# Projecting five key-side matrices chunk by chunk of the depth

**Profiler page.** How to read it: one execution, slowest core, us unless ns; L and a number is a source line. 1 busy time by engine, 2 the same in 40 slices (tenths; PEclk the granted TensorE clock), 3 DMA queues, 4 the chain that set the end, 5 groups by cost and what they waited for, 6 DMA issues and landing times.

```text
span 313.5 us, 4301 instructions; the slowest of 8 cores (308.4 to 313.5 us)
## 1 busy us (share of the span) xinstructions
PE 185.0 (59%) x1524; PEld 95.8 (31%) x1524; DVE 178.2 (57%) x520; ACT 104.6 (33%) x259; POOL 112.4 (36%) x99
## 2 busy tenths in 40 slices
PE   7799999999997883814840654046332424233250
PEld 6578898455544550401310110001000000000010
DVE  1775570057379845687389878957435454535620
ACT  2767063249324531211360331063212142211210
POOL 0100404415045047422250686076545453355000
PEclk9798899999997996765995555555555555555555
DMA  6999999989997989999999999999999999999950
GB/s 176 290 321 330 341 334 312 336 289 347 326 349 231 291 281 312 331 348 340 337 338 337 344 326 330 344 327 321 343 331 344 332 344 335 338 328 335 315 195 17
DMA packets 15317, 97.53 MB, mean 311 GB/s; under 512 B 1712, under 2 KB 2240, under 8 KB 6464
## 3 DMA queue, kind: packets, MB, share of 16 engines
q0 software_dynamic: 9824, 67.12, 64.3%
q1 hardware_dynamic: 5472, 30.14, 29.7%
HBM read 96.99 MB, written 0.26 MB: 310 GB/s over the span
## 4 chain that ended last, share of the span: by engine, by line
DMA 39%; PE 37%; DVE 10%; ACT 4%; issue 4%; POOL 3%; SPq 1%; POOLq 0%; ACTq 0%; DVEq 0%
DMA wo<-in_uv,expert 28%; DMA wo<-in_uv,tail 6%; PE ps L594 5%; PE ps L640 4%; DMA v_rows<-in_uv,expert 3%; PE ps L376 3%; PE ps L368 3%; PE ps L377 3%; PE ps L484 2%; DMA r<-in_xT 2%; DVE wo L1190 2%; PE ps L491 2%; PE ps L401 2%; PE ps L627 2%; PE ps L448 2%
## 5 line engine op out<-in xcount | busy, mean ns | idle before, releaser
L640 PE MATMUL ps<-v_rows,rstd_b 128*32 128x256 f32 x304 | 37.0, 575 | 60.1 <-ACT rstd_b L845 59.5
L960 POOL DMA_INDIRECT v_rows<-in_uv,expert x36 | 44.2, 1229 | 58.9 <-PE ps L640 44.8
L1190 DVE CUSTOM_DVE_ANT_0 v_rows<-v_rows,r 128x1024 f32<-128x1024 f32 x38 | 46.5, 1222 | 24.3 <-DMA v_rows<-in_uv,expert 24.3
L640 PE MATMUL ps<-wo,rstd_b 128*32 128x256 f32 x208 | 26.8, 606 | 51.3 <-ACT rstd_b L845 50.2
L840 ACT ACTIVATE act_out<-act_in,stat 128x1 f32<-128x1 f32 x64 | 18.9, 295 | 112.5 <-DVE act_in L1190 112.5
L960 POOL DMA_INDIRECT wo<-in_uv,expert x24 | 32.6, 1358 | 35.7 <-PE ps L640 32.2
L1190 DVE CUSTOM_DVE_ANT_0 wo<-wo,r 128x1024 f32<-128x1024 f32 x26 | 31.8, 1222 | 15.1 <-DMA wo<-in_uv,expert 15.1
L640 PEld LDWEIGHTS ps<-v_rows,rstd_b 128*32 128x32 f32 x304 | 7.6, 132 | 86.7 <-ACT rstd_b L845 84.7
L1202 DVE SCALAR_TENSOR_TENSOR wgt<-act_out,rgsum,gate 128x1 f32<-128x1 f32 x64 | 14.0, 219 | 31.4 <-ACT act_out L840 31.3
L845 ACT ACTIVATE rstd_b<-own,wgt 128x32 f32<-128x32 f32 x64 | 20.6, 321 | 20.4 <-DVE wgt L1202 20.4
L640 PEld LDWEIGHTS ps<-wo,rstd_b 128*32 128x32 f32 x208 | 5.2, 136 | 72.4 <-ACT rstd_b L845 68.2
(11 more groups left out here) (183 smaller groups left out, 338.2 us busy)
## 6 DMA issues: line engine op xcount, KB each, us to landing
r<-in_wq SPq DMA_DIRECT2D x4, 2048.0 KB, 21.1
r<-in_w_q SPq DMA_DIRECT2D x8, 512.0 KB, 13.1
r<-in_w SPq DMA_DIRECT2D x2, 2048.0 KB, 16.7
wo<-in_w_out SPq DMA_DIRECT2D x1, 4096.0 KB, 18.3
r<-in_xT SPq DMA_DIRECT2D x8, 256.0 KB, 7.3
k_raw<-in_w_k SPq DMA_DIRECT2D x3, 512.0 KB, 8.9
r<-in_w_v SPq DMA_DIRECT2D x1, 1376.0 KB, 15.1
keys<-in_keys SPq DMA_DIRECT2D x1, 1024.0 KB, 17.1
```

The source lines that it names most:

```text
L640: mm = pe.matmul(ps[c * WT:(c + 1) * WT, MIX_BANK[wave], 0:QUARTER], spread[:, n % 4, :], v_part(n)[:, c * QUARTER:(c + 1) * QUARTER], sta ...
L960: pool.indirect_dma_start(rows, None, table, bass.IndirectOffsetOnAxis(ap=at, axis=0)).then_inc(got, 16)
L1190: dve.tensor_tensor_reduce(u_part(n), u_part(n), h_reps[n // (TILES // 2)], 1.0, 0.0, ALU.mult, ALU.add, act_in[:, n:n + 1]).then_inc(S["d ...
```

**Starting point.**

- Time, median of 3 runs: 314.99 us (313.64 to 315.77)
- Profiled execution: time, and span of its slowest core: 315.25 us, 313.5 us
- Spans of the 8 cores: 308.4 to 313.5 us
- TensorE matmuls busy: 185.0 us (59%)
- VectorE / ScalarE / GpSimd busy: 178.2 / 104.6 / 112.4 us
- Bytes moved by DMA, mean rate: 97.53 MB, 311 GB/s
- Chain that ended last, largest shares: DMA 39%, TensorE 37%, VectorE 10%

**Computes.**

```python
def reference(x, ln1_g, w_in, ...):
    a = rms_norm(h, ln1_g[l])
    proj = a @ w_in[l]
    q_n, kc, vc, kss, vss, kw, vw, gt, q_s, k_s, v_s = jnp.split(proj, split_idx, axis=-1)
    o_n = nsa_attention(q_n, kc, vc, kss, vss, kw, vw, gt, ...)   # compressed, selected and windowed branches
    o_s = swa_attention(q_s, k_s, v_s, swa_sinks[l], swa_slopes)  # window of 128 tokens, with sinks
    h = h + jnp.concatenate([o_n, o_s], axis=-1) @ w_out[l]
    h = h + peer_ffn(rms_norm(h, ln2_g[l]), ...)   # 8 heads, 16 of 16384 experts each, for every token
    return rms_norm(h, lnf_g)
```

**Change tried.** The weights of all five matrices are laid out by chunk (128 rows of 640 columns) and loaded chunk by chunk, each just ahead of its chunk of x. TensorE takes one chunk after the other and adds, for each, 15 products into five open banks. The split weights sit in a ring of three chunks, and the landed ones in eight buffers, so that no load waits. The squares are computed in between, the sum over the tokens stands between the seventh and the eighth chunk, and on VectorE the low part of the value weights (`v_lo`) now stands ahead of the mean (`ms`).

```diff
@@ -61,7 +61,8 @@
 FEW, LATER = 8, (0, 1, 2, 3, 8, 4, 5, 6, 7)
 
 KC, VC, KS, KW, KSW = range(5)
-RAW_SLOT = {KC: 0, VC: 1, KS: 2, KW: 1, KSW: 0}
+KINDS = 5
+K_RING = 3
 
 
 SMALL = {"ident": P, "gain1": KD, "gain2T": KD, "pe": 2 * LP}
...
@@ -209,8 +210,8 @@
     with ExitStack() as first:
         sb1 = lambda name, shape, dt=F32R: first.enter_context(nc.sbuf_tensor(name, shape, dt))
         x_hi, x_lo = sb1("x_hi", [P, KD, SEQ]), sb1("x_lo", [P, KD, SEQ])
-        k_hi, k_lo = sb1("k_hi", [P, 2, KD, P]), sb1("k_lo", [P, 2, KD, P])
-        k_landed = sb1("k_raw", [P, 2, KD, P], F32)
+        k_hi, k_lo = sb1("k_hi", [P, K_RING, KINDS, P]), sb1("k_lo", [P, K_RING, KINDS, P])
+        k_landed = sb1("k_raw", [P, 3, KINDS * P], F32)
         v_hi, v_lo = sb1("v_hi", [P, KD, V_COLS]), sb1("v_lo", [P, KD, V_COLS])
     wo = sb("wo", [P, KD, D])
     gains = sb("gains", [P, 2, QUARTER])
...
@@ -226,7 +227,9 @@
     vals_flat = vals[:, :, :].rearrange("p t c -> p (t c)")
     zeros = vals_flat[:, 0:P]
     probsT = v_rows[:, 8:10, :].rearrange("p a b -> p (a b)").rearrange("p (s c q) -> p s c q", s=4, c=TT)
-    k_raw = [k_landed[:, 0], k_landed[:, 1], t_n[:, :, :].rearrange("p s (k c) -> p (s k) c", c=P)]
+    k_raw = [k_landed[:, k] for k in range(3)] + [part(r1, KD * SEQ + D + SEQ + i * KINDS * P, KINDS * P) for i in range(4)]
+    k_raw += [t_n[:, :, :].rearrange("p s c -> p (s c)")[:, 0:KINDS * P]]
+    k_raw = [a.rearrange("p (n c) -> p n c", n=KINDS) for a in k_raw]
     slots = [wo[:, 2 * i:2 * i + 2, :].rearrange("p k c -> p (k c)") for i in range(4)]
     slots += [v_rows[:, 2 * i:2 * i + 2, :].rearrange("p k c -> p (k c)") for i in range(5)]
     u_part = lambda n: slots[slot_of(n)][:, 0:D]
...
@@ -303,26 +306,13 @@
             def load(dst, src, s):
                 sp.dma_start(dst, src).then_inc(s, 16)
 
-            def load_k(n):
-                load(k_raw[RAW_SLOT[n]], w["w_k"][n].rearrange("p (k c) -> p k c", k=KD), k_in[n])
-
-            def load_kc(a):
-                cols = slice(a * KD // 2, (a + 1) * KD // 2)
-                load(k_raw[RAW_SLOT[KC]][:, cols], w["w_k"][KC].rearrange("p (k c) -> p k c", k=KD)[:, cols], kc_in[a])
-
-            load_kc(0)
-            load(small[:, :], w["small"], small_in)
-            load(xT[:, 0, :], w["xT"][0], xT_in[0])
-            load_kc(1)
-            for k in range(1, KD):
+            for k in range(KD):
+                load(k_raw[k], w["w_k"][k].rearrange("p (n c) -> p n c", n=KINDS), k_in[k])
+                if k == 0:
+                    load(small[:, :], w["small"], small_in)
                 load(xT[:, k, :], w["xT"][k], xT_in[k])
-            load_k(VC)
-            load_k(KS)
             load(own[:, :], w["own"], own_in)
             load(v_raw, w["w_v"].rearrange("p (k c) -> p k c", k=KD), v_in)
-            sp.wait_ge(S["k_low"], VC)
-            load_k(KW)
-            load_k(KSW)
             for k in range(KD):
                 load(w_q[:, k, :], w["w_q"][k], q_in[k])
             sp.wait_ge(S["x_low"], KD)
...
@@ -332,7 +322,7 @@
             load(w1[:, w1_half(0)], w["w1"][0].rearrange("p (l v c) -> p l v c", v=2, l=LP // 2), w1_in[0])
             sp.wait_ge(S["rstd_spread"], 1)
             load(w1[:, w1_half(1)], w["w1"][1].rearrange("p (l v c) -> p l v c", v=2, l=LP // 2), w1_in[1])
-            sp.wait_ge(S["projected"], 5)
+            sp.wait_ge(S["projected"], KD)
             load(tabs, w["tabs"], tabs_in)
             load(w2[:, :, :, :], w["w2"].rearrange("p (v h c) -> p v h c", v=2, h=2), w2_in)
             load(keys[:, :, :, :], w["keys"].rearrange("p (h c n) -> p h c n", h=2 * PAIRS, c=2), keys_in)
...
@@ -352,30 +342,22 @@
 
         @block.tensor
         def _(pe):
-            def project_k(n):
-
-                width = SWA_KEYS if n == KSW else SEQ
-                cols = slice(SEQ - width, SEQ)
-                dst = ps[:, K_BANK[n], 0:width]
-                behind = 1 if n == KC else KD
-                if n > KC:
-                    pe.wait_ge(S["k_high"], n)
-                for k in range(KD + behind):
-                    if k < KD:
-                        if n == KC:
-                            pe.wait_ge(S["x_high"], k + 1)
-                            pe.wait_ge(S["kc_high"], k // (KD // 2) + 1)
-                        pe.matmul(dst, k_hi[:, n % 2, k, :], x_hi[:, k, cols], start=(k == 0), stop=False)
-                    b = k - behind
-                    if b == 0 and n > KC:
-                        pe.wait_ge(S["k_low"], n)
-                    if b >= 0:
-                        if n == KC:
-                            pe.wait_ge(S["x_low"], b + 1)
-                            pe.wait_ge(S["kc_low"], b // (KD // 2) + 1)
-                        pe.matmul(dst, k_hi[:, n % 2, b, :], x_lo[:, b, cols], start=False, stop=False)
-                        mm = pe.matmul(dst, k_lo[:, n % 2, b, :], x_hi[:, b, cols], start=False, stop=(b == KD - 1))
-                mm.then_inc(S["projected"], 1)
+            def project_k(k):
+
+                def products(weights, x, start, stop):
+                    for n in range(KINDS):
+                        width = SWA_KEYS if n == KSW else SEQ
+                        mm = pe.matmul(ps[:, K_BANK[n], 0:width], weights[:, k % K_RING, n, :], x[:, k, SEQ - width:],
+                                       start=start, stop=stop)
+                    return mm
+
+                pe.wait_ge(S["k_high"], k + 1)
+                pe.wait_ge(S["x_high"], k + 1)
+                products(k_hi, x_hi, k == 0, False)
+                pe.wait_ge(S["k_low"], k + 1)
+                products(k_lo, x_hi, False, False)
+                pe.wait_ge(S["x_low"], k + 1)
+                products(k_hi, x_lo, False, k == KD - 1).then_inc(S["projected"], 1)
 
             def project_v(t):
 
...
@@ -454,16 +436,15 @@
             pe.wait_ge(S["zeroed"], 1)
             for _ in range(WARM_UPS):
                 pe.matmul(ps[:, SPREAD_BANK, 0:P], zeros, zeros, start=True, stop=True)
-            for n in (KC, VC, KS):
-                project_k(n)
+            for k in range(KD - 1):
+                project_k(k)
 
             pe.wait_ge(own_in, 16)
             pe.wait_ge(S["squares_added"], KD - 1)
             for t in range(TT):
                 mm = pe.matmul(ps[:, SPREAD_BANK, t:t + 1], square_sum[:, t * P:(t + 1) * P], ones[:, 0:1], start=True, stop=True)
             mm.then_inc(S["squares_summed"], 1)
-            project_k(KW)
-            project_k(KSW)
+            project_k(KD - 1)
 
             pe.wait_ge(S["diagonal"], 1)
             pe.matmul(bank(SPREAD_BANK), ones, diag_r, start=True, stop=True).then_inc(S["rstd_spread"], 1)
...
@@ -708,16 +689,21 @@
 
         @block.scalar
         def _(act):
-            def split_k(n):
-                act.wait_ge(k_in[n], 16)
-                if n >= 2:
-                    act.wait_ge(S["projected"], n - 1)
-                act.copy(k_hi[:, n % 2], k_raw[RAW_SLOT[n]]).then_inc(S["k_high"], 1)
+            def split(k):
+                act.wait_ge(k_in[k], 16)
+                if k >= K_RING:
+                    act.wait_ge(S["projected"], k - K_RING + 1)
+                act.copy(k_hi[:, k % K_RING], k_raw[k]).then_inc(S["k_high"], 1)
+                if k == 0:
+                    act.wait_ge(small_in, 16)
+                act.wait_ge(xT_in[k], 16)
+                act.activation(x_hi[:, k, :], xT[:, k, :], ACT.Copy, scale=gain1[:, k:k + 1]).then_inc(S["x_high"], 1)
 
             def square(k):
 
                 if k >= 2:
                     act.wait_ge(S["squares_added"], max(1, k - 2))
+                act.wait_ge(xT_in[k], 16)
                 act.activation(squares[:, k % 2, :], xT[:, k, :], ACT.Square).then_inc(S["squared"], 1)
 
             def exponentials(n):
...
@@ -740,22 +726,18 @@
                 act.copy(probsT[:, n % 4, 0:c, :], turned_ps(n)[:, 0:c, :]).then_inc(S["pT_kept"], 1)
 
             for k in range(KD):
-                if k < 2:
-                    half_kc = slice(k * KD // 2, (k + 1) * KD // 2)
-                    act.wait_ge(kc_in[k], 16)
-                    act.copy(k_hi[:, 0, half_kc], k_raw[RAW_SLOT[KC]][:, half_kc]).then_inc(S["kc_high"], 1)
-                if k == 0:
-                    act.wait_ge(small_in, 16)
-                act.wait_ge(xT_in[k], 16)
-                act.activation(x_hi[:, k, :], xT[:, k, :], ACT.Copy, scale=gain1[:, k:k + 1]).then_inc(S["x_high"], 1)
-            split_k(VC)
-            split_k(KS)
-            for k in range(KD):
-                square(k)
-            split_k(KW)
+                split(k)
+                if k == 4:
+                    square(0)
+                    square(1)
+                if k == 5:
+                    square(2)
+                    square(3)
+                if k == 6:
+                    for kk in range(4, KD):
+                        square(kk)
             act.wait_ge(v_in, 16)
```

(67 more changed lines are left out.)

**Effect.** Slower: a run takes 2.2% more time than it did.

The changed kernel took 321.85 us (median of 5 executions, 321.37 to 323.60), the kernel before 315.77 us (median of 5, 313.64 to 326.12). The ratio is 1.0225, with a 95% interval of 1.0174 to 1.0275. That lies outside the range of 313.0 to 317.2 us. The ratio leaves out executions in which one die was clearly slower than the other, and the two of the changed kernel that stay in it (321.49 and 323.60 us) had slow cores on both dies.

The account below looks back on a forecast made before the run. TensorE was taken to bound the kernel up to the root's spread, the DMA later. TensorE's 1 to 1.5 us gain was lost waiting for the root, the spread 0.4 us later, the rest unchanged: 315.3 us, range 313.0 to 317.2.

Parts of the forecast that it names:

- a stage at full clock: Key-product stage: mean served at once, TensorE at full clock, spread 2.5 us earlier, 312.5 us; faster by over 1%: 0.06.
- TensorE would be 1 to 1.5 us ahead: Key products: 15 per chunk fill the slow start's gaps, so the last ends at about 38.4 us instead of 39.6.
- the spread would then wait for the root until 40.1 us: End of the key-product stage: the spread comes 0.4 us later than before, TensorE's gain turning into a wait.
- The sum of squares: Ahead of the root: one chunk follows it instead of two matrices, 15 products or about 3.4 us; ends about 35.0.
- the chain from there to the diagonal: From the end of the sum to the diagonal: 4.9 us as before, so the diagonal is ready at 39.9.
- VectorE's subtraction of the value weights: Low part of the value weights, 3.02 us, now ahead of the mean: ends near 35.4, adds some 0.3 us.
- the rest would be unchanged and a shift partly taken up: Behind the spread: the rest of the kernel unchanged, full DMA queues taking up part of any shift.

**Why the prediction was wrong.**

**The main cause.** The measured loss is a matter of TensorE's clock. Its granted clock can fall to 0.81 for a pair of cores (0 and 1, 2 and 3, ...) and stay there until about 120 us, and the slowest core is the metric. Such a pair, and each of its cores, is called capped here. In the profiled execution of the changed kernel the pair with the long stretch ended at 318.0 and 319.7 us, the pair without it at 307.0 and 311.6. From the spread of the root to the first gather of experts the slowest core needed 64.5 us and the fastest 56.1; behind it the DMA was at nine tenths or more on both, and the 8.5 us were never made up. The new order of the products has no part in this price: the kernel before, in an execution with all its pairs capped, needed 64.5 us on every core too, and 55.7 to 56.3 at full clock. On each of two chips on which both kernels were run again, the change made the capped stretch more frequent: 16 of 24 pairs against 13 of 44 on one, 17 of 24 against 15 of 124 on another. One capped pair of four is enough, so the share counts steeply: at 33 of 48 pairs of the changed kernel, an estimate for independent pairs is (15/48)^4, so 1% of executions without a capped pair, and all 17 of the changed kernel had one; at 15 of 124 the same estimate gives 60%, and 18 of 31 had none. In the measured comparison four of the five executions of the kernel before took 313.6 to 316.7 us and the fifth 326.1, while all five of the changed one had a capped pair and took 321.4 to 323.6.

**What the prediction said of the clock.** It took the granted clock as it stood in the trace: below full for a while in this stage (0.81 from 23 to 29 us), full speed behind it. It named a stage at full clock as the way to be faster, and had no term for a clock that stays low through the rest. That is the step that failed. Such a stretch costs 8.8 us between the spread and the first gather (64.5 against 55.7). The short one in the trace of before (on one core 0.81 from 23 to 29 us, 1.00 again from 36) was a sign that the clock could fall here.

**That TensorE would be 1 to 1.5 us ahead.** The direction was right, and the size was too small. The last key product was to end at about 38.4 us; the spread behind it stood at 34.3 to 36.4 us on the eight cores, against 37.8 to 40.2 before. Part of this is clock: in another execution of the kernel before, with none of its cores at 0.81 in this stage, it stood at 36.3 to 38.0.

**That the spread would then wait for the root until 40.1 us, so that nothing is gained.** Wrong in its times. The sum of squares was to end at about 35.0 us, the chain from there to the diagonal was priced at 4.9 us, as before, so that the diagonal would be ready at 39.9, and some 0.3 us were added for VectorE's subtraction of the value weights, which was to end near 35.4. The sum ended at 29.7 to 32.9 us, the chain took 2.1 to 4.8 us, the subtraction ended at 32.3 to 33.8, and the diagonal was ready at 34.3 to 35.8. A wait there was, on the five cores that were ahead: the spread waited 0.18 to 1.67 us for the diagonal, while on the other three it came with the last product. The chain had changed in two ways. The root took 1.02 us instead of 3.67 on all eight cores; but the mean now stood behind the subtraction of 3.02 us, and where the sum ended early it waited for it: on core 1 from 29.7 to 32.25 us. The 3.67 us were no price of the root. In another execution of the kernel before, it took 1.02 us on the core where it began before that subtraction, and 3.67 on one where it began within it. The trace from which the prediction was made had it too: on its core 3 the root began 0.88 us ahead of the subtraction. Timeline:

```profile
28.66 1.02 POOL L924 TENSOR_TENSOR rstd<-ms,half 128x4 f32<-128x4 f32 x1 [13.85 <-DVE ms L1228]
29.54 3.02 DVE L1230 TENSOR_TENSOR v_lo<-r,v_hi 128x2752 fp32r<-128x2752 f32 x1 [1.03 <-ACT v_hi L757]
```

By moving that subtraction ahead of the mean, the change took the collision away. The Trainium skill, SBUF — State Buffer, section "Who interferes with whom", states that a VectorE instruction with two SBUF inputs contends with a GpSimd instruction that reads SBUF; by that rule the trace agrees, 3.67 against 1.02 us.

**That the rest would be unchanged and a shift partly taken up.** Both held at equal clock, one among the capped cores and one among the others. Capped cores kept the stage's gain nearly whole: their medians are 320.0 and 319.7 us on two chips against 322.8 and 323.2, about 3 us. Uncapped cores did not: 311.4 and 312.5 us against 311.2 on both. Of ten such cores of the changed kernel in three traces the median spread came at 35.4 us and the median first gather at 93.3; of the eight cores of the kernel before in an execution at full clock, 37.2 and 93.2. TensorE came so early that it had to wait 0.31 to 2.75 us for the query weights of the experts, still on their way through a full DMA. Timelines of core 7 of the changed kernel, the worst, and of core 6 of the kernel before, the 64 matmuls with these weights:

```profile
85.23 6.36 PE L575 MATMUL ps<-r 128*32 128x256 f32 x64 [2.54 <-DMA r<-in_wq]
```

```profile
85.05 3.66 PE L594 MATMUL ps<-r 128*32 128x256 f32 x64
```

Core 7 waited 2.54 us, and then ran the 64 matmuls in 6.36 us instead of 3.66. Its window says why:

```profile
85.00:91.00 6.00, 5.77 (x59) 3.15 (x62) 2.52 (x11) 0.07 (x1) 0.00 (x0) 0.52 0.98 339
```

The granted clock was 0.52, near the lower of its two levels, 1.2 GHz, after TensorE had stood idle. What the early spread had won there was gone at 91 us. Core 6 of the same execution waited 0.31 us only and kept its gain.

**What stays open.** Which part of the change makes the capped stretch more frequent is not settled. A start without a gap is not needed for it: with a later start, 39 of 40 pairs were capped. More warm-ups in the kernel before gave 20 of 40 against 51 of 96 without, though they left gaps of up to 4.97 us. Pushing the narrow products behind the wide ones gave 38 of 40. With the three products of one matrix in a row it was 28 of 48, on a chip where the kernel before had 82 of 140. So of the three variants of the changed kernel only the one that gave up the rotation over the banks had the share of before. That favours the order of the products, but the change itself was not tried on that chip, and elsewhere it had 33 of 48. Pauses behind each chunk gave 8 of 20 pairs, against 16 of 24 of the changed kernel on that chip, which is too few to tell. That denser work of TensorE brings the cap on is argued, not shown. How often the cap came also differs widely by chip for one and the same kernel (59%, 30% and 12% of pairs), so a comparison of a few executions has that chance in its verdict: on the chip with 30%, the changed kernel had the lower median, 323.60 against 325.44 us.

**What to carry to other kernels.**

When a trace shows TensorE's granted clock at 0.81 even for a short stretch of an 8-core kernel, price that level for all that follows, and count by core how often it comes; look at spans and clocks of every core before explaining a median. Here the new front won 2 to 3 us, and the lower clock that came more often with it costs 8.8 us in the stages behind. Where a stage is won, look for the transfer that the earlier engine will run into. A duration in a trace may hold a collision: ask what else ran in that moment before carrying it over to another order, and look at the same instruction on the other cores.

**What the runs showed of the hardware.**

- The granted clock has a third level beside 1.00 and 0.50: 0.81, for both cores of a pair. In one execution cores 4 and 5 had it from 12 us on, while cores 6 and 7 stood at 1.00 from 29 to 72 us. The Trainium skill, TensorE: Matmul & The Clock Gate, section "Seeing it yourself", tells of a limiter that takes a whole die to 13/16 of the clock and holds it while the load lasts. The level agrees (0.81), the extent doesn't: here it went by pairs within a die. Nor did it always hold with the load: before, it ended on core 6 ahead of 36 us with TensorE busy throughout.
- From the spread of the root to the first gather of experts a core at 0.81 takes 64.5 us, in the changed kernel and in the kernel before alike, and one at full clock 55.7 us in the kernel before.
- A four-column root on GpSimd takes 1.02 us when it begins outside, and 3.67 us when it begins within VectorE's subtraction of 2752 columns.
- After a wait of 2.54 us of TensorE the 64 matmuls behind it took 6.36 us instead of 3.66, at a granted clock of 0.52. After a wait of 2.05 us, on core 1 of the same execution, they took 3.66 us.
